# First norm of an eight-core encoder layer: x ahead of w_ada, square sums on TensorE, norm steps between modulation terms, and the retention's v tiles among its q and k units

### Which function is being tuned?

```python
mod = (silu(c) @ w_ada + b_ada).reshape(b, 9, 1, 1024)
sh1, sc1, g1, sh2, sc2, g2, sh3, sc3, g3 = [mod[:, i] for i in range(9)]

h = rmsnorm(x, norm_ffn1) * (1 + sc1) + sh1
x = x + 0.5 * g1 * ((silu(h @ w1) * (h @ w3)) @ w2)

h = rmsnorm(x, norm_mix) * (1 + sc2) + sh2
z = h @ w_in        # split into qa, ka, va (attention), qr, kr, vr, ret_gate (retention), two merge gates
oa = rmsnorm(diff_attention(rope(norm(qa)), rope(norm(ka)), va))
qr, kr = retnet_rotate(qr), retnet_rotate(kr)
y = retention(qr, kr, vr, decay_f) + flip(retention(flip(qr), flip(kr), flip(vr), decay_b))
y = rmsnorm(y) * silu(ret_gate)
x = x + g2 * ((sigmoid(merge_a) * (oa @ w_a) + sigmoid(merge_r) * (y @ w_r)) @ w_out)

h = rmsnorm(x, norm_ffn2) * (1 + sc3) + sh3
x = x + 0.5 * g3 * swiglu(h)
```

### Which lines change?

At the start x's first half is loaded by two queues ahead of w_ada, the first w1 and w3 tiles wait for w_ada tiles, and the bias and gain loads go between the two halves of w_ada. TensorE adds up the squares of all chunks in PSUM, in place of VectorE; VectorE multiplies x by the norm between the modulation terms, into buffers of its own for all 16 pieces; the last modulation step is shared out, even chunks on ScalarE and odd ones on VectorE. The staged w_ada tiles start after the first norm, and their places in the first block move by four steps. In the retention the 32 v tiles are put behind the units 4 to 15, two or three to a unit, with two weight buffers of their own, and ScalarE copies all of them. The setup then waits for the last v tile, since its tables lie where these weight buffers lie. The diff, cut to its core:

```diff
     ADP = [view(OFF_FREE + 16 * K + i * 4 * K, F32, [1024]) for i in range(11)]
     ADP += [view(OFF_FREE + 84 * K + i * 4 * K, F32, [1024]) for i in range(5)]
-    ACCA = [view(OFF_FREE + 122 * K + i * 4 * K, F32, [1024]) for i in range(2)]
+    ACCA = view(OFF_FREE + 122 * K, F32, [1024])
+    ACCF = [view(OFF_FREE + (76 + i * 4) * K, F32, [1024]) for i in range(2)]
+    SQ0 = [view(OFF_FREE + (106 + i * 2) * K, F32, [512]) for i in range(4)]
+    NM0 = [[view(OFF_FREE + (o + c * 2) * K, F32, [512]) for c in range(NCH)] for o in (118, 16)]
     ADS = [view(OFF_FREE + 126 * K + i * 4 * K, F32, [1024]) for i in range(2)]
...
     PT = view(OFF_FREE + 48 * K + 512, BF16, [3, 2, 512])
-    WS = [view(OFF_FREE + o * K, BF16, [NCH, 256]) for o in (76, 80, 56)]
+    WS = [view(OFF_FREE + o * K, BF16, [NCH, 256]) for o in (76, 80, 56, 48, 52)]
...
     def sp_prologue(sp):
-        for dst, src in ((CT, cT_d), (ONESF, ones_d), (BADA, bada_d), (GAINS, gains_d)):
-            sp.dma_start(out=dst, in_=src).then_inc(CON.sem, CON.up('all', 16))
+        sp.dma_start(out=CT, in_=cT_d).then_inc(CTL.sem, CTL.up('in', 16))
+        sp.dma_start(out=ONESF, in_=ones_d).then_inc(ONL.sem, ONL.up('in', 16))
+        for c in range(1, NCH, 2):
+            sp.dma_start(out=XT[:, c, 0:1024], in_=x_v[:, c, 0:1024]).then_inc(XL[0][c].sem, XL[0][c].up('in', 16))
         for g in range(2):
+            if g:
+                for dst, src in ((BADA, bada_d), (GAINS, gains_d)):
+                    sp.dma_start(out=dst, in_=src).then_inc(CON.sem, CON.up('all', 16))
             for k in range(NCH):
                 i = g * NCH + k
...
-                sp.wait_ge(ADA.sem, ADA.at(1))
+                sp.wait_ge(HTD.sem, HTD.at(((0, 0), NCH - 2)))
+                sp.wait_ge(HTV.sem, HTV.at(((0, 0), NCH - 1)))
             sp.dma_start(out=ADS[i % 2], in_=wada_d[i * 128:(i + 1) * 128, :]).then_inc(
...
     def act_x_loads(act):
-        for c in range(NCH):
+        for c in range(0, NCH, 2):
             act.dma_start(out=XT[:, c, 0:1024], in_=x_v[:, c, 0:1024]).then_inc(XL[0][c].sem, XL[0][c].up('in', 16))
...
+    def acc_of(g):
+        return ACCF[g] if g < 2 else ACCA
...
     def dve_ada_term(dve, g, k):
...
+        acc = acc_of(g)
...
-            if g >= 2:
-                dve.wait_ge(ADA.sem, ADA.at(0 if g == 2 else g - 1))
+            elif g == 2:
+                dve.wait_ge(HTD.sem, HTD.at(((0, 0), NCH - 2)))
+            elif g > 2:
+                dve.wait_ge(ADA.sem, ADA.at(g - 1))
...
     def pe_ada(pe, g):
         pe.wait_ge(ADV.sem, ADV.at((g, NCH - 1)))
-        acc = ACCA[g] if g < 2 else ACCA[0]
+        acc = acc_of(g)
         for j in range(8):
             mm = pe.matmul(ada_ps(g)[:, j:j + 1], lhsT=acc[:, j * 128:(j + 1) * 128], rhs=ONESF[:, 0:1],
                            start=True, stop=True)
         mm.then_inc(ADA.sem, ADA.up(g))
+    def pe_prologue(pe):
+        pe.wait_ge(ONL.sem, ONL.at('in'))
+        for c in range(NCH):
+            for g in range(2):
+                pe.wait_ge(NSQ.sem, NSQ.at(((0, g), c)))
+                pe.matmul(ps(sum_bank(0, g)), lhsT=ONESF, rhs=SQ0[c % 2 * 2 + g], start=(c == 0),
+                          stop=(c == NCH - 1)).then_inc(NSS.sem, NSS.up(((0, g), NCH - 1 - c)))
+        for g in range(2):
+            pe_ada(pe, g)
+    def act_first_norm(act):
+        act.wait_ge(EPC.sem, EPC.at('set'))
+        for c in range(NCH):
+            for g in range(2):
+                x_ready(act, 0, g, c)
+                if c >= 2:
+                    act.wait_ge(NSS.sem, NSS.at(((0, g), NCH - 1 - (c - 2))))
+                act.activation(out=SQ0[c % 2 * 2 + g], in_=XT[:, c, tok(g)], func=AF.Square).then_inc(
+                    NSQ.sem, NSQ.up(((0, g), c)))
+        for g in range(2):
+            act_rs(act, 0, g)
+        act.wait_ge(MODS.sem, MODS.at(('na', 0)))
+        for g in range(2):
+            for c in range(0, NCH, 2):
+                act.wait_ge(NMU.sem, NMU.at(((0, g), c)))
+                act.activation(out=HTG[:, c, tok(g)], in_=NM0[g][c], func=AF.Identity, scale=NA[:, c:c + 1],
+                               bias=MOD[:, c:c + 1]).then_inc(HTD.sem, HTD.up(((0, g), c)))
+    def dve_first_norm(dve):
+        for g in range(2):
+            for k in range(NCH):
+                dve_ada_term(dve, g, k)
+                if k == 0:
+                    dve.wait_ge(NRS.sem, NRS.at(((0, g), 0)))
+                if g and k == 0:
+                    dve.wait_ge(ADV.sem, ADV.at((0, 3)))
+                dve.tensor_tensor(out=NM0[g][k], in0=XT[:, k, tok(g)], in1=FRS[g], op=ALU.mult).then_inc(
+                    NMU.sem, NMU.up(((0, g), k)))
+        dve_mod(dve, 0)
+        dve_mod(dve, 1)
+        dve.wait_ge(MODS.sem, MODS.at(('na', 0)))
+        for g in range(2):
+            for c in range(1, NCH, 2):
+                dve.wait_ge(NMU.sem, NMU.at(((0, g), c)))
+                dve.tensor_scalar(out=HTG[:, c, tok(g)], in0=NM0[g][c], scalar1=NA[:, c:c + 1],
+                                  scalar2=MOD[:, c:c + 1], op0=ALU.mult, op1=ALU.add).then_inc(
+                    HTV.sem, HTV.up(((0, g), c)))
...
-    ADA_PLACES = ([(0, 'u', i) for i in range(1, 2 * NFC, 2)] + [(0, 'd', i) for i in range(2 * NCH) if i % 5 != 4]
-                  + [(1, 'u', i) for i in range(0, 2 * NFC - 2, 2)])
+    ADA_PLACES = ([(0, 'u', i) for i in range(5, 2 * NFC, 2)] + [(0, 'd', i) for i in range(2 * NCH)]
+                  + [(1, 'u', i) for i in range(0, 2 * NFC - 4, 2)])
...
     def sum_bank(n, g):
-        return (7, 5)[g % 2] if late(n, g) else 6 + g if early(n, g) else 6
+        return (7, 5)[g % 2] if late(n, g) else 6 + g if early(n, g) else 4 if n == 0 and g == 1 else 6
...
+                elif j == 0:
+                    pool.wait_ge(WAL[1][0].sem, WAL[1][0].at('in'))
                 elif j == 1:
-                    pool.wait_ge(WAL[1][4].sem, WAL[1][4].at('in'))
+                    pool.wait_ge(WAL[1][6].sem, WAL[1][6].at('in'))
+                elif j == 2:
+                    pool.wait_ge(ADA.sem, ADA.at(1))
                 for dst, src in ((W1s[sl], w1_d[i]), (W3s[sl], w3_d[i])):
...
     def pe_ffn(pe, n):
         if n == 0:
-            pe.wait_ge(CON.sem, CON.at('all'))
-            for g in range(2):
-                pe_square_sum(pe, n, g)
-            pe_ada(pe, 0)
-            pe_ada(pe, 1)
+            pe_prologue(pe)
...
                 for k in range(NCH):
                     if m < 2:
-                        pe.wait_ge(HTD.sem, HTD.at(((n, tg * 2 + half), k)))
+                        ht_made = HTV if n == 0 and tg == 0 and k % 2 else HTD
+                        pe.wait_ge(ht_made.sem, ht_made.at(((n, tg * 2 + half), k)))
...
                 if n == 0 and tg == 0 and m == 0:
-                    dve.wait_ge(ADV.sem, ADV.at((1, NCH - 1)))
+                    dve.wait_ge(ADA.sem, ADA.at(1))
+                    dve.wait_ge(HTD.sem, HTD.at(((0, 1), NCH - 2)))
+                    dve.wait_ge(HTV.sem, HTV.at(((0, 1), NCH - 1)))
                 dve.tensor_tensor(out=GT[:, f, half * 512:(half + 1) * 512], in0=SL[q], in1=ps(2 * q + 1),
                                   op=ALU.mult).then_inc(GLU.sem, GLU.up((n, tg, f, half)))
...
     LOADS = [('q', 0), ('k', 0), ('v', 0), ('q', 1), ('k', 1), ('v', 1),
-             ('rq', 0), ('rk', 0), ('rq', 1), ('rk', 1), ('rv', 0), ('rv', 1), ('rg', 0), ('rg', 1)]
+             ('rq', 0), ('rk', 0), ('rq', 1), ('rk', 1), ('rg', 0), ('rg', 1), ('rv', 0), ('rv', 1)]
     COL = {'q': (0, 256), 'k': (512, 256), 'v': (1024, 256), 'rq': (1536, 128), 'rk': (1792, 128),
            'rv': (2048, 256), 'rg': (2560, 256)}
-    SLOT = {load: i % 3 for i, load in enumerate(LOADS)}
+    SLOT = dict(zip(LOADS, (0, 1, 2, 0, 1, 2, 0, 1, 2, 0, 1, 0, 3, 4)))
+    WAS_THERE = {load: was for i, load in enumerate(LOADS) for was in LOADS[:i] if SLOT[was] == SLOT[load]}
...
     def pool_win(pool, load):
-        i = LOADS.index(load)
         sl = SLOT[load]
         c0, w = COL[load[0]]
         c0 += load[1] * w
-        if i >= 3:
-            mm, key = last_mm(LOADS[i - 3])
+        if load in WAS_THERE:
+            mm, key = last_mm(WAS_THERE[load])
             pool.wait_ge(mm.sem, mm.at(key))
-        elif i < 2:
+        elif load[0] == 'rv':
+            pool.wait_ge(PVM.sem, PVM.at((1, 1, 3, NT - 1)))
+        elif sl < 2:
             pool.wait_ge(UPB.sem, UPB.at((0, 1, NFC - 1, 1)))
...
     RET_UNITS = [((z, pr), 0, g) for pr in range(2) for z in ('rq', 'rk') for g in range(4)]
+    RV_TILES = [(('rv', i), tt) for i in range(2) for tt in range(NT)]
+    def rv_tiles(i):
+        return RV_TILES[(i - 4) * 32 // 12:(i - 3) * 32 // 12] if 4 <= i < 16 else []
...
     def pe_rqk(pe):
...
+            for load, tt in rv_tiles(i):
+                pe_tokens(pe, load, (tt,))
...
     def act_rqk(act):
...
+            for load, tt in rv_tiles(i):
+                act.wait_ge(VMM.sem, VMM.at((load, tt)))
```

(47 more changed lines are left out.)

### Where does the old version spend its time?

How to read it: one execution, slowest core, us unless ns; L and a number is a source line. 1 busy time by engine, 2 the same in 40 slices (tenths; PEclk the granted TensorE clock), 3 DMA queues, 4 the chain that set the end, 5 groups by cost and what they waited for, 6 DMA issues and landing times.

```text
span 1803.7 us, 27284 instructions; the slowest of 8 cores (1795.8 to 1803.7 us)
## 1 busy us (share of the span) xinstructions
PE 1667.7 (92%) x9796; PEld 845.1 (47%) x9796; DVE 763.4 (42%) x1204; ACT 689.7 (38%) x1044; POOL 222.3 (12%) x302
## 2 busy tenths in 40 slices
PE   0699999999998899998998897999999999999999
PEld 0344444444443455545554674444444444444444
DVE  2644444444366624383336467434562222221111
ACT  1522111222247489966994256222342221211100
POOL 0000101001004200031003227000000010100100
PEclk9999999999999899999999998999999999999999
DMA  9866949567370100003001203422123363833733
GB/s 254 238 140 141 184 110 191 135 145 157 61 135 12 24 13 2 1 1 66 2 2 18 36 2 50 68 35 36 24 47 71 71 111 67 161 70 70 112 66 92
DMA packets 53731, 145.30 MB, mean 81 GB/s; under 512 B 11872, under 2 KB 14688, under 8 KB 53600
## 3 DMA queue, kind: packets, MB, share of 16 engines
q0 software_dynamic: 32960, 83.96, 29.0%
q1 hardware_dynamic: 19488, 55.40, 9.2%
q10 hardware_dynamic: 1152, 4.19, 0.9%
HBM read 214.90 MB, written 8.39 MB: 124 GB/s over the span
## 4 chain that ended last, share of the span: by engine, by line
PE 80%; ACT 7%; DVE 5%; issue 4%; SPq 1%; DMA 1%; POOL 1%; ACTq 0%; DVEq 0%; POOLq 0%
PE pp L579 17%; PE pp L550 16%; PE pp L556 16%; PE pp L1423 6%; ACT arena L1106 5%; PE pp L1018 5%; PE pp L1070 4%; PE pp L1463 3%; PE pp L1053 3%; PE pp L832 2%; PE pp L1444 2%; PE pp L1440 2%; DMA arena<-w_ada 1%; SPq L276 1%; PE pp L340 1%
## 5 line engine op out<-in xcount | busy, mean ns | idle before, releaser
L550 PE MATMUL pp<-arena 128*128 128x512 bf16 x1408 | 336.2, 380 | 7.1 <-ACT arena L485 4.4
L556 PE MATMUL pp<-arena 128*128 128x512 bf16 x1408 | 334.3, 380 | 0.0
L579 PE MATMUL pp<-arena 128*128 128x512 bf16 x1408 | 305.4, 379 | 0.0
L651 DVE TENSOR_TENSOR arena<-arena,pp 128x512 bf16<-128x512 f32 x176 | 120.9, 688 | 412.2 <-PE pp L556 401.2
L605 ACT ACTIVATE arena<-pp 128x512 f32<-128x512 f32 x176 | 104.8, 597 | 463.0 <-PE pp L550 463.0
L1106 ACT ACTIVATE arena<-pp 128x1024 bf16<-128x1024 f32 x256 | 239.1, 1044 | 11.8 <-PE pp L1053 11.6
L550 PEld LDWEIGHTS pp<-arena 128*128 128x128 bf16 x1408 | 137.8, 98 | 176.6 <-issue 14.2
L579 PEld LDWEIGHTS pp<-arena 128*128 128x128 bf16 x1408 | 137.8, 98 | 167.6 <-issue 3.4
L556 PEld LDWEIGHTS pp<-arena 128*128 128x128 bf16 x1408 | 138.2, 98 | 166.9 <-issue 1.9
L1070 PE MATMUL pp<-arena 128*128 128x129 bf16 x2048 | 164.5, 221 | 9.3 <-ACT arena L1106 6.9
L1070 PEld LDWEIGHTS pp<-arena 128*128 128x128 bf16 x2048 | 117.0, 98 | 71.5 <-issue 69.3
(11 more groups left out here) (146 smaller groups left out, 1423.1 us busy)
## 6 DMA issues: line engine op xcount, KB each, us to landing
arena<-w_ada SPq DMA_DIRECT2D x72, 512.0 KB, 9.1
arena<-f1w POOLq DMA_DIRECT2D x44, 512.0 KB, 10.4
arena<-f2w POOLq DMA_DIRECT2D x44, 512.0 KB, 8.5
outT<-arena SPq DMA_DIRECT2D x15, 512.0 KB, 5.7
arena<-f1w POOLq DMA_DIRECT2D x16, 384.0 KB, 13.6
arena<-f2w POOLq DMA_DIRECT2D x16, 384.0 KB, 11.8
arena<-f1w POOLq DMA_DIRECT2D x16, 320.0 KB, 16.7
arena<-w_in POOLq DMA_DIRECT2D x10, 512.0 KB, 5.7
```

Source lines behind the costliest of these rows:

```text
L550: mm = pe.matmul(ps(2 * q), lhsT=W1s[sl][:, k, fl * 128:(fl + 1) * 128], rhs=HTG[:, k, half * 512:(half + 1) * 512], start=(k == 0), stop= ...
L556: mm = pe.matmul(ps(2 * q + 1), lhsT=W3s[sl][:, k, fl * 128:(fl + 1) * 128], rhs=HTG[:, k, half * 512:(half + 1) * 512], start=(k == 0), s ...
L579: mm = pe.matmul(ps(4 + half), lhsT=W2s[j % 2][:, f, dl * 128:(dl + 1) * 128], rhs=GT[:, f, half * 512:(half + 1) * 512], start=(f == 0), ...
L651: dve.tensor_tensor(out=GT[:, f, half * 512:(half + 1) * 512], in0=SL[q], in1=ps(2 * q + 1), op=ALU.mult).then_inc(GLU.sem, GLU.up((n, tg, ...
```

### What were the times without the change?

| | us |
|---|---|
| time before, median of the runs | 1819.72 |
| lowest of the runs | 1819.58 |
| the profiled execution's own time | 1805.24 |
| its span (slowest core, in the profile) | 1803.7 |
| TensorE busy in the span | 1667.7 (92%) |
| VectorE busy | 763.4 (42%) |
| ScalarE busy | 689.7 (38%) |
| GpSimd busy | 222.3 (12%) |

### What did the forecast say?

It took full DMA engines and then a serial tail to bound the start, and TensorE, except for its holes, the retention. 1819.7 - 15.5 (start) - 5 (retention) = 1799 us, range 1789 to 1812.

### Did it help?

New time over old: 0.9922, so faster.

| | before | after |
|---|---|---|
| first measurement, median of the runs, us | 1819.22 | 1810.49 |
| its ratio, with 95% interval | | 0.9922 [0.9896, 0.9947] |
| second measurement, us | 1805.18 | 1796.08 |
| its ratio, with 95% interval | | 0.9943 [0.9926, 0.9959] |
| profiled execution, us | 1805.24 | 1795.0 |

The change makes the kernel faster by 9 to 10 us (0.6%), less than half of the forecast 20.5. In the first measurement the runs of the changed kernel lie in two groups, 1793.6 to 1796.3 us and 1808.6 to 1811.7, according to whether some pairs of cores had a granted clock of 0.96 in place of 0.98, so that its ratio mixes them; the second measurement and the two profiles do not have that.

The account below looks back on a forecast made before the run.

Parts of the forecast that it names:

- The tail at the start: Start: 5.5 us less from the last w_ada product to the modulation sums, 8 us less from there to steady work.
- The last w_ada product 3 us sooner: Start: 1 MB of f1w no longer competes early, so the last w_ada should come some 3 us sooner.
- May give 1 us back: Start: staged w_ada and x's second half come no earlier, as DMA engines stay full; may cost 1 us.
- The retention: Retention stage: v tiles fill 11 us of TensorE loss, the exposed setup gives back some 5.5; net about 5 us.
- The strongest way to no gain: Up-projection waits for full DMA engines until about 86 us; exposed setup drops TensorE to 1.2 GHz: about 1822 us.

### Why was the prediction right in its direction and more than twice too large?

The change makes the kernel faster by 9.1 us (1796.08 against 1805.18 us on one chip, ratio 0.9943 [0.9926, 0.9959]; the first measurement had 0.9922 [0.9896, 0.9947]). The main cause is the shorter tail between the last w_ada product and the steady up-projection: 14.4 us were won there, 6.9 of them were lost again before the first block's half was over, and the retention adds about 3 (all on the slowest core, 7, in both traces). With the start's part alone the kernel took 1799.05 us against 1805.93, with the retention's part alone 1802.32 against 1805.18.

- **The tail at the start: right.** The forecast was 5.5 us less from the last product to the modulation sums, by letting one sum of 3.4 us stand behind it; 9.5 us became 3.7, so 5.8. It was 8 us less from the sums to steady work, by eight modulations on each of two engines; 17.8 became 10.2, so 7.5. Steady work begins at 71.58 us in place of 85.98, where 15.5 us were forecast in all.
- **The last w_ada product 3 us sooner: only 1, since VectorE and not the transfer set its end.** The forecast held the DMA engines to be the bound: 1 MB of first-block weights (f1w) no longer goes first, so the last tile comes some 3 us earlier. The tile did land 2.1 us earlier, at 53.1 us in place of 55.2. But VectorE's last product ends at 57.65 us (58.69 before), and in both kernels VectorE reaches it late: before, it worked without a pause from 38.6 us on and began that product 2.2 us after its tile had landed; in the changed kernel its second product waits behind the norm until 31.7 us, then each tile costs it 1.8 us, and it begins the last one 3.3 us after the landing. With its multiplications put four terms later it waited for tiles instead (2.19 and 3.36 us on the slowest core) and ended 2.5 us sooner in the mean of the eight cores. Even so the kernel took 1797.04 us, no less than the 1796.08 of the changed kernel: the first staged w_ada tile came no earlier and took the gain back.
- **"May give 1 us back": this step failed, by 6 us.** The prediction saw that the staged w_ada tiles would come no earlier, and put 1 us on that; it has no term for where the diff moved their places: in the first down-projection every one of 16 steps now carries a term, where three steps were free. On core 7 the lead falls there from 14.4 to 7.5 us (on the other cores by 1.4 to 6.2): TensorE waits 3.66 us for a modulation sum, and then runs at the lower clock (the sum takes 3.54 us and not 1.84). The transfers on the chain of waits are two w_ada tiles of 12.34 and 9.83 us, with the next weights' queue taking 75% of the DMA engines' time and w_ada's 24%. Tiles beside those weights were nearly as slow in the kernel before (8.7 to 10.9 us); what it had was the free steps to wait in. With the three steps free again the loss was gone: a lead of 11.0 us into that down-projection and 11.1 out of it, no wait on TensorE, and 1789.98 against 1805.93 us.
- A page of the Trainium skill bears on that (DMA: Bandwidth & Descriptors, "Queues, rings and completion order"): each DMA engine takes the queues that have work in turn, a packet at a time. The trace agrees in that both queues moved data in the same 12 us, but they did not share evenly: 474 packets of the weights' queue went to 216 of w_ada's, and 75% of the engines' time to 24%.
- **The retention: right in kind, 5 us forecast, 3.3 seen in the trace.** From the first product to the recurrence's first transpose 78.1 us became 68.0: 10.1 won, 11 forecast. From there to the first scores 39.1 became 45.9 us: 6.8 given back, 5.5 forecast. The wait at the third gate tile grew by 4.0 us (4.79 in place of 0.81), and the 7 us at a clock of 0.58 behind it cost about 3 more; the forecast does not say how its 5.5 is divided between the two. With the setup moved ahead of the last v tiles the 6.8 us were gone, 1.4 of them came back as a wait among the units, and the kernel took 1788.78 against 1805.93 us.
- **The strongest way to no gain** had two parts, the early up-projection waiting behind full DMA engines until about 86 us, and the clock down at the gate tiles. The second happened as named. The first did not on core 7, which kept its 14.4 us through that up-projection; the wait for staged w_ada came some 200 us later, in the down-projection. The two losses together, 6.9 and 6.8 us, took about half of the gain, not all of it.

What stays open: how much the first staged tile costs at the start. In the two traces of the changed kernel VectorE's waits of up to 4.3 us for it left TensorE's lead within 0.9 us of what it was, and waits of 6.3 to 8.2 us cost 1.9 to 5.4 us; no run changed that alone. Nor does any run have both the three free steps and the setup ahead of the last v tiles.

### What carries over to other kernels?

When a change starts a stage earlier, follow the next things that this stage consumes, one by one, to where they are issued: a stream with two staging buffers has about two steps for each tile, and a burst of other weights in the same steps is enough to put it on the critical path. Count the free steps of such a schedule before and after; three of 16 were worth 6.9 us on the slowest core here. Work that fills a hole pushes out whatever hid in that hole (here the setup), so place that work first.

### What did the runs show of the hardware that was not expected?

A 512 KB w_ada transfer took 9.3 to 12.3 us while the other queue had about 75% of the DMA engines' time, against 4.0 and 4.4 us where that queue had 15%. A hole of 3.7 to 4.8 us on TensorE was followed by a stretch at the lower clock that cost about 3 us more (a mean of 0.58 over 7 us in the retention, 0.96 over the 77 us of the down-projection), so each hole was worth 1.6 to 1.8 times its length.
